# A hybrid attention and RG-LRU layer: a rewritten start, seven places for probabilities, and a quarter of the normed input made on POOL

## What was changed

It makes several edits together.

- x chunk 0 is issued first, and head 0's weights in two transfers right behind it, into a place of their own in `attn_mixT` (`w0`); VectorE casts one half and POOL the other (`pool_wqk0`). x chunk 1 follows, then constants and position terms, then the other chunks. The barrier on semaphore `start` goes; the small constants of ScalarE become a planned item, and the warm-up matmuls read a constant tile that POOL fills.
- The `wgate` pieces are loaded and cast in front of `wu`. POOL's order now comes from the plan.
- POOL makes the last quarter of each chunk of `hT` (`pool_h`), under a semaphore `hp`; whoever waited for four quarters waits for three and `hp` (`wait_h`).
- `pt` gets four more places in the parts of `attn_mixT` of heads 3 and 2. `places()` assigns each pair of steps the place unused the longest: of seven in heads 0 and 1, of five in head 2, of three in head 3.
- The first scores of a block wait for q; the keys and values of the block's own piece are waited for by halves, at the step that reads them.
- The plan has new costs, due steps and ranks. The rest of the program is as it was.

```diff
+def places():
+    last, out = [None] * 7, []
+    for p in range(NG // 2):
+        h = STEPS[2 * p][0] // 4
+        s = min(range(3 if h == 3 else 5 if h == 2 else 7), key=lambda i: -1 if last[i] is None else last[i])
+        out.append((s, last[s]))
+        last[s] = p
+    return out
+PLACE = places()
...
 def weight_pieces():
-    out = [("wqk", 0, c, 384) for c in range(8)] + [("wgate", c, 0, 512) for c in range(2)]
+    out = [("wgate", c, 0, 512) for c in range(2)]
...
 LAG = 0.25
-X_US = 2.4
-AHEAD = 16
+X_US = 1.9
+EARLY = {"u": 16, "gi": 8, "o": -8, "gr": -2, "attT": -2, "g": 16, "ones": 8, "onesE": 2, "q": 4, "v": -2}
+AHEAD = 22
 LRU_STEPS = 48
+LRU_FIRST = 92
 def plan():
...
-    lead = [-30, -30, -20, -8, 8, 20, 40, 56]
+    lead = [-24, -31, -34, -14, -8, 12, 42, 50]
     for c in range(8):
         before = XSLOT[c][1]
         for q in range(4):
-            add(("x", c, q), [("h", before, 3)] if before is not None else [], lead[c], X_US, "DMA")
+            add(("x", c, q), [("h", before, 2), ("hp", before)] if before is not None else [], c - 50, X_US, "DMA")
             add(("sq", c, q), [("x", c, q)], lead[c])
+            if c == 0 and q == 1:
+                add(("consts",), [("x", 0, 1)], lead[0])
+        if c == 0:
+            for half in range(2):
+                add(("w0", half), [("x", 0, 3)], -49.9, 2.8, "DMA")
+            add(("cast0", 0), [("w0", 0)], -39, 2.0, "DVE")
+            add(("cast", 0), [("w0", 1)], -39, 3.4, "POOL")
         add(("ones", c, 0), [("sq", c, 1)], lead[c] + 1)
         add(("ones", c, 1), [("sq", c, 3), ("ones", c, 0)], lead[c] + 1)
         add(("rt", c), [("ones", c, 1)], lead[c] + 1)
-        for q in range(4):
+        for q in range(3):
             add(("h", c, q), [("rt", c)], lead[c] + 1)
+        add(("hp", c), [("rt", c), ("cast", 0)], lead[c] + 1, 2.2, "POOL")
     for n in range(16):
         h, I = n // 4, n % 4
-        lo = NSTART[n - 1] + (12 if I == 0 else 0) if n else -30
-        hi = NSTART[n] - 6 if n else -20
+        if I == 0:
+            lo, hi = (NSTART[n - 1] + 36, NSTART[n] - 6) if n else (-36, -20)
+        else:
+            lo, hi = NSTART[n - 1] + 8 * I - 2, NSTART[n] + 8 * I - 4
...
         if G % 2:
-            add(("exp", G // 2), [("S", G), ("PV", G - 6) if G >= 6 else None], G, 0.19 + 2 * (512 - col0) * 0.00083,
-                "ACT")
+            gone = PLACE[G // 2][1]
+            add(("exp", G // 2), [("S", G), ("PV", 2 * gone + 1) if gone is not None else None], G,
+                0.19 + 2 * (512 - col0) * 0.00083, "ACT")
         before = ("po",) + ((n, 0) if m else (n - 1, 1))
-        add(("PV", G), [("exp", G // 2)] + ([("vev", n, 0), ("vev", n, 1)] if first else [])
-            + ([before + (1,)] if kb == 0 and G else []), G, (512 - col0) / 128 * 0.075, "PE")
+        add(("PV", G), [("exp", G // 2), ("vev", n, piece) if piece is not None else None,
+                        before + (1,) if kb == 0 and G else None], G, 0.04 + (512 - col0) / 128 * 0.058, "PE")
         if kb % 8 == 3 and kb // 8 == I or kb == 8 * I + 7:
-            add(("po", n, m, int(kb == 8 * I + 7)), [("PV", G), ("attb", n - 1) if n and m == 0 else None], G)
+            add(("po", n, m, int(kb == 8 * I + 7)), [("PV", G), ("attb", n - 1) if n and m == 0 else None], G, 0.85 + 0.2 * m)
...
-    add(("wu",), [("x", 7, 3), ("rstd", 1)], NSTART[2], 9.0, "POOL")
+    add(("wu",), [("x", 7, 3), ("rstd", 1), ("hp", 7)], NSTART[2], 10.0, "POOL")
...
             if name in ("S", "PV"):
-                return (1, 0 if name == "S" else 1)
-            if name in ("gr", "gi", "attT") or item[-1] == 1 and name in COST:
-                return (0, due) if due <= 0 else (2, due)
-            return (0, due) if due <= 0 else (2, due)
+                late = len(seen["S"]) - len(seen["PV"]) >= 10
+                return (1, int((name == "S") == late))
+            return (0, due) if due <= EARLY.get(name, 0) else (2, due)
         if eng[item] == "ACT":
             if name == "exp":
                 return (1, 0)
-            return (0, aim[item]) if 2 * len(seen["exp"]) - len(seen["PV"]) >= 2 else (2, aim[item])
+            early = 2 * len(seen["exp"]) - len(seen["PV"]) >= 0 and len(seen["S"]) - 2 * len(seen["exp"]) < 4
+            return (0 if early else 2, aim[item])
         if eng[item] == "DVE":
-            first = {"po": 0, "ubcopy": 1, "kev": 1, "vev": 1, "qev": 1, "attTev": 1, "oadd": 1, "conv": 2}
+            first = {"po": 0, "ubcopy": 0, "kev": 2, "vev": 0, "qev": 0, "attTev": 0,
+                     "conv": 2, "iiu": 4, "attb": 1, "gate": 2, "garg": 0}
             return (first.get(name, 3), aim[item])
         return (0, aim[item])
...
+        w0 = attn_mixT[:].rearrange("p g t -> p (g t)")[:, 2048:8192].bitcast(F32).rearrange("p (c n) -> p c n", n=384)
...
         pt = [sb(f"pt{i}", [128, 2, 512], BF) for i in range(3)]
+        pt += [attn_mixT[:, h, i * 1024:(i + 1) * 1024].rearrange("p (b t) -> p b t", t=512)
+               for h in (3, 2) for i in range(2)]
...
         def sp_program(e):
-            e.dma_start(out=cb_sb[:], in_=cbf[:, :]).then_inc(S["constb"], 16)
+            sp_x(e, 0, (0, 1))
             e.dma_start(out=pv[:], in_=pvec[:, :]).then_inc(S["const"], 16)
             e.dma_start(out=lam_sb, in_=lamv.rearrange("p (a d) -> p a d", d=64)).then_inc(S["const"], 16)
-            sp_x(e, 0)
-            sp_weights(e, 0, 2)
+            sp_x(e, 0, (2, 3))
+            for half in range(2):
+                e.dma_start(out=w0[:, 4 * half:4 * half + 4, :],
+                            in_=wqkv_v[0, :, 4 * half:4 * half + 4, :]).then_inc(S_w0[half], 16)
             sp_x(e, 1)
-            sp_weights(e, 3, 7)
+            e.dma_start(out=cb_sb[:], in_=cbf[:, :]).then_inc(S["constb"], 16)
             sp_aug(e, 0)
+            sp_aug(e, 1)
             sp_x(e, 2)
             sp_x(e, 3)
-            sp_aug(e, 1)
             sp_x(e, 4)
             sp_x(e, 5)
...
+        def pool_h(e, c):
+            e.wait_ge(S["rt"], c + 1)
+            e.tensor_tensor(out=hT[:, 6:8, c * 512:(c + 1) * 512], in0=xst[XSLOT[c][0]][:, 6:8, :],
+                            in1=rt[c % 2][:].unsqueeze(1).broadcast_to([128, 2, 512]),
+                            op=ALU.mult).then_inc(S["hp"], 1)
...
+            e.memset(Vr[:, :, :, 128:129], 1.0).then_inc(S["poolc"], 1)
+            pool_wqk0(e)
+            for name, *ix in ORDER["POOL"]:
+                if name == "hp":
+                    pool_h(e, *ix)
+                elif name == "rstd" and ix[0] < 15:
+                    pool_rstd(e, *ix)
+                elif name == "wu":
+                    pool_weights(e, *pieces_of("wgate"))
+                    pool_weights(e, *pieces_of("wu"))
+                elif name in ("wg", "wo"):
+                    pool_weights(e, *pieces_of(name))
+                elif name == "cast" and ix[0] > 0:
+                    pool_weights(e, *pieces_of("wqk", *ix))
             pool_weights(e, *pieces_of("wup", 0))
             pool_rstd(e, 15)
             pool_weights(e, pieces_of("wup", 1)[0], len(PIECES) - 1)
...
             I, p = n % 4, G // 2
             col0, diag = geom(I, kb)
             if m == 0 and kb == 0:
-                e.wait_ge(S["kev"], 2 * (n + 1))
                 e.wait_ge(S["qev"], n + 1)
                 e.wait_ge(S_aug[n % 2], 32 * (n // 2 + 1))
+            if m == 0 and kb in (8 * I, 8 * I + 4):
+                e.wait_ge(S["kev"], 2 * n + 1 + (kb - 8 * I) // 4)
             if p >= 2 and kb % 2 == 0:
                 e.wait_ge(S["exp"], p - 1)
             piece = n - I + kb // 8
             kT = KT[0:68, piece % NRING, m, kb % 8 * 128:(kb % 8 + 1) * 128]
             out = PS[p % 2][:, kb % 2, :]
             i = e.matmul(out[:, col0:512], lhsT=kT, rhs=QT[0:68, n % 2, m, col0:512], start=True, stop=not diag)
+            if G == 1:
...
-            if p >= 3:
-                e.wait_ge(S["pv"], 2 * p - 4)
-            e.activation(out=pt[p % 3][:, :, col0:512], in_=PS[p % 2][:, :, col0:512],
+            place, before = PLACE[p]
+            if before is not None:
+                e.wait_ge(S["pv"], 2 * before + 2)
+            e.activation(out=pt[place][:, :, col0:512], in_=PS[p % 2][:, :, col0:512],
                          func=AF.Exp).then_inc(S["exp"], 1)
...
+            e.wait_ge(S_w0[0], 16)
+            for c in range(4):
+                i = e.tensor_scalar(out=wqk_b[:, c, :], in0=w0[:, c, :], scalar1=pcol(PC_GMIX + c), scalar2=None,
+                                    op0=ALU.mult)
+            i.then_inc(S["wqk0d"], 1)
```

More of the change, by code:

```diff
@@ L44 @@
 NSTART = [STEPS.index((n, 0, 0)) for n in range(16)] + [NG]
-SEMS = ("const", "constb", "lamp", "poolc", "actc", "dvec", "start",
-        "sq", "ones", "ln", "rt", "h",
+def places():
[7 more added lines that the diff above has]
+PLACE = places()
+SEMS = ("const", "constb", "lamp", "poolc", "actc", "dvec",
+        "sq", "ones", "ln", "rt", "h", "hp",
```

(46 more changed lines are left out.)

121 lines of the change are left out of this document (54 added, 67 removed).

## The computation

```
h = rmsnorm(x, norm_mix_g)
q, k, v, u, g = split(h @ w_in, 5 parts of 512)
A = diff_attention(q, k, v)           # 4 heads, two causal softmax maps each, ALiBi,
                                      # map 0 minus lam times map 1, per-head RMSNorm
R = rg_lru(conv4(u)) * gelu(g)        # gates r and i from block-diagonal weights, scan over time
x = x + concat(A, R) @ w_out
x = x + relu(rmsnorm(x) @ w_up) ** 2 @ w_down
y = rmsnorm(x)
```

## The kernel as it stood

| | |
|---|---|
| median of 3 runs | 1213.78 us (1213.19 to 1215.53) |
| the profiled execution | 1214.76 us, span of its slowest core (core 4) 1213.7 us |
| spans of the 8 cores | 1207.1 to 1213.7 us |
| TensorE (PE) busy | 1084.5 us, 89% |
| VectorE (DVE) busy | 692.9 us, 57% |
| ScalarE (ACT) busy | 595.2 us, 49% |
| GpSimd (POOL) busy | 152.8 us, 13% |

### One profiled run, no edit

One profiled execution on the slowest core, in us unless ns is written; L12 is line 12 of the kernel. 1 busy time (PEld: TensorE's weight loads), 2 busy tenths in 40 slices (PEclk: granted clock), 3 DMA queues, 4 the chain that ended last, 5 costly groups with the idle time before them and its releaser, 6 DMA issues.

```text
span 1213.7 us, 22855 instructions; the slowest of 8 cores (1207.1 to 1213.7 us)
## 1 busy us (share of the span) xinstructions
PE 1084.5 (89%) x7464; PEld 603.0 (50%) x7464; DVE 692.9 (57%) x1371; ACT 595.2 (49%) x766; POOL 152.8 (13%) x220
## 2 busy tenths in 40 slices
PE   3778989898889789797899998999999999999994
PEld 1345646565556456565665543444444444444442
DVE  2575477778778887877843444543334344333456
ACT  3475777578797667887655642310230032013332
POOL 2000240000020000200031001520311032011000
PEclk7798989999899999999999989999999999999998
DMA  7951230000010000100048201640422052121016
GB/s 201 275 150 38 72 97 2 3 13 10 2 35 2 2 22 2 35 1 3 2 140 276 100 1 36 190 122 1 130 79 70 4 160 85 32 75 39 1 70 208
DMA packets 45953, 84.47 MB, mean 70 GB/s; under 512 B 4112, under 2 KB 8592, under 8 KB 45840
## 3 DMA queue, kind: packets, MB, share of 16 engines
q1 hardware_dynamic: 45840, 83.01, 22.2%
HBM read 74.61 MB, written 8.39 MB: 68 GB/s over the span
## 4 chain that ended last, share of the span: by engine, by line
PE 69%; DVE 14%; issue 6%; ACT 4%; DMA 4%; POOL 1%; SPq 1%; DVEq 1%; ACTq 0%; POOLq 0%
PE PS L842 18%; PE P L897 17%; PE P L678 6%; PE PS L662 6%; PE P L787 4%; PE P L693 4%; PE P L732 3%; PE P L719 3%; DVE area_l L1200 2%; DMA wst<-wqkv 2%; ACT pt L913 2%; PE P L752 2%; DVE hT L1324 2%; PE P L705 1%; DVE area_l L1229 1%
## 5 line engine op out<-in xcount | busy, mean ns | idle before, releaser
L913 ACT ACTIVATE pt<-PS 128x1024 bf16<-128x1024 f32 (+1 forms) x320 | 276.6, 893 | 134.3 <-PE P L678 81.1
L1043 ACT ACTIVATE QT<-PS 128x512 f32<-128x512 f32 x128 | 76.3, 597 | 310.2 <-PE PS L842 303.2
L662 PE MATMUL PS<-QT,KT 68*128 68x512 bf16 (+3 forms) x640 | 170.7, 354 | 30.6 <-ACT pt L913 28.9
L678 PE MATMUL P<-Vr,pt 128*128 128x129 bf16 x2176 | 174.0, 224 | 6.7 <-DVE att L1112 2.8
L678 PEld LDWEIGHTS P<-Vr,pt 128*128 128x128 bf16 x2176 | 146.1, 99 | 49.7 <-issue 13.6
L1370 DVE TENSOR_TENSOR hT<-P,hT 128x512 f32<-128x512 f32 x128 | 88.0, 691 | 120.3 <-PE P L897 120.3
L897 PE MATMUL P<-attn_mixT,Vr 128*128 128x512 bf16 x512 | 131.4, 379 | 1.9 <-DVE hT L1370 1.9
L897 PE MATMUL P<-lru_mixT,area_w 128*128 128x512 bf16 x512 | 131.4, 379 | 0.0
L842 PE MATMUL PS<-area_l,area_w 128*128 128x512 bf16 x512 | 111.2, 379 | 0.0
L662 PEld LDWEIGHTS PS<-QT,KT 68*128 68x128 bf16 x640 | 53.4, 99 | 76.7 <-issue 47.9
L609 POOL TENSOR_TENSOR sm<-sm,mhalf 128x4 f32<-128x4 f32 x16 | 18.0, 1126 | 520.5 <-DVE sm L1126 520.5
(11 more groups left out here) (113 smaller groups left out, 1375.2 us busy)
## 6 DMA issues: line engine op xcount, KB each, us to landing
wst<-wup SPq DMA_DIRECT2D x64, 256.0 KB, 3.2
wst<-wdn SPq DMA_DIRECT2D x64, 256.0 KB, 3.2
area_l<-xf SPq DMA_DIRECT2D x20, 512.0 KB, 12.1
hT<-xo SPq DMA_DIRECT2D x4, 2048.0 KB, 14.2
yT<-hT SPq DMA_DIRECT2D x16, 512.0 KB, 3.3
wst<-wqkv SPq DMA_DIRECT2D x32, 192.0 KB, 2.4
lru_mixT<-xf SPq DMA_DIRECT2D x8, 512.0 KB, 8.5
wst<-wout SPq DMA_DIRECT2D x16, 256.0 KB, 3.5
```

The costliest lines, as they stand in the source:

```text
L662: i = e.matmul(out[:, col0:512], lhsT=kT, rhs=QT[0:68, n % 2, m, col0:512], start=True, stop=not diag)
L678: i = e.matmul(PO[qi // 2][:, qi % 2, :], lhsT=pt[G // 2 % 3][:, G % 2, qi * 128:(qi + 1) * 128], rhs=Vr[:, piece % NRING, kb % 8, :], sta ...
L913: e.activation(out=pt[p % 3][:, :, col0:512], in_=PS[p % 2][:, :, col0:512], func=AF.Exp).then_inc(S["exp"], 1)
L1043: e.activation(out=sqm[ui % 2], in_=P[ui % 4][:], func=AF.Square).then_inc(S["upsq"], 1)
```

## Expected

TensorE was taken as nearest to full, with two queue-made holes in the opening and 62 us of idle spread through the middle. 26 us before block 2 plus 8 from places, off 1214.76, gave 1180 us; range 1163 to 1203.

## Measured

The edit saved 4.1% of the run time.

The changed kernel takes 1164.1 us (median of 4 runs, 1162.9 to 1165.8), the kernel before in the same runs 1214.2 us (1213.2 to 1215.5). The ratio is 0.9588, 95% interval 0.9571 to 0.9604: 50 us less. The profiled execution took 1163.39 us, its slowest core (core 5) 1162.3 us. 1180 was forecast, 34 us less. The range, 1163 to 1203, held the time by 1.1 us, but two terms of the sum were far off, in opposite directions. In some executions the cores of one die run at a lower granted clock and take longer; all times here leave those out, which for the kernel with three places leaves a single run.

What follows compares the result with a forecast made beforehand.

Steps and rivals of the forecast that it cites:

- the likeliest case: Whole kernel: 34 us gained, 26 up to block 2 and 8 in the middle, 1180 us; chance 0.46.
- the middle gives more: Rival, block 2 to 620 us: more TensorE idle time goes, 19 us instead of 8, 1169 us; chance 0.14.
- The arrival of x1: Start: x0, constants, head 0's weights and x1, 5.99 MB at 222 GB/s, are in at 28.1 us.
- First scores at 43.6 us: Start: from x1's arrival through squares, ones, rt, h1, q and copies to first scores, 16 us earlier than 59.57.
- `pool_h` at 2.2 us and turns: Each chunk's last quarter takes POOL 2.2 us; taking turns with VectorE, a chunk needs 5.9 us, 1 us later.
- the multiply on POOL hurts: Rival: VectorE waits 2.2 us in each chunk, 6 of the 26 us lost, places give nothing, 1193 us; chance 0.21.
- x6 at 58 us: Load queue: x6 waits behind `sp_aug(2)` for the first block's scores until about 58 us.
- The hole behind `wgate`: Before block 2: with `wgate` gone from in front of `rstd(0)`, TensorE's 12.9 us hole goes.
- Block 2 at 93.5 us: First scores of block 2, by TensorE's 47.2 us of work taking 49.9 after 43.6: 26 us earlier than 119.25.
- The places, 8 us: Middle: seven, five and three places for probabilities cut TensorE's 23.7 us of waits for exps by a third.
- The planner's new costs, priorities and aims ... taken as 0: All queues reordered by the plan: between none and 8 us either way, taken as 0.
- the replanned middle is worse: Rival: late k copies on VectorE hold fill banks, recurrent rows grow, 1229 us at 7 us a row; chance 0.09.

Runs made afterwards that it cites:

- the kernel with three places: The changed kernel with three places for probabilities in all heads, the order planned for them: 1190.5 us in a single run.

## Review

### Why the prediction held, and where its steps failed

The forecast was 34 us and the gain 50, inside the range. That the time fell inside it is in part luck: the start gave 13.7 us for 26 and the middle 35.7 for 8. Had the start given its 26, the time would have been about 1152 us, outside the range. 1164.1 us also lies below the likeliest case's own range, 1171 to 1190; the nearest case was the rival "the middle gives more", 1169 us at 0.14.

- **The arrival of x1** (28.1 us): within 1 us, last square at 28.94.
- **First scores at 43.6 us: wrong, 53.8.** The sum followed one chain, x1 to ones to rt to h1 to q, and left out what stands ahead of each link in TensorE's order. About 6 of the 10 us are the ones matmuls of chunk 1, behind POOL's cast and block 0's k and v. Another 2 each are the k piece of chunk 1 ahead of q and, ahead of the scores, the v piece with the ones of chunk 3. "Piecewise waits on kev and vev keep the second halves of k0 and v0 off this path" was wrong: the scores no longer wait for the copies, but the matmuls themselves still stand in front.
- **`pool_h` at 2.2 us and turns:** right in size. 2.34 us alone, 3.40 where it meets VectorE; three multiplies of VectorE and POOL's one take 5.65 us together, 5.9 in the sum. The likeliest case priced the loss at the 1 us by which h1 is later; taking the quarter back is worth 8 us, 4.5 of them ahead of the first scores. The rival "the multiply on POOL hurts" had this right in size (6 us) and its other half, that the places give nothing, wrong. By the lock that the Trainium skill states (SBUF — State Buffer, Who interferes with whom) the quarter buys VectorE nothing, and this case agrees: a multiply of VectorE went from 1.21 us to up to 3.38 beside POOL's.
- **x6 at 58 us: wrong, 70.7.** The queue was named and its wait too, but it was timed from first scores at 43.6 and 14 us for block 0; they came at 53.8 and it took 16. No hole of over 3 us was forecast. No single wait was longer, but two of 2.5 us for exps came, and 5 us of idle in 16, worth 4.4 us. Chunk 7's squares, forecast before 80 us, start at 89.9.
- **The hole behind `wgate`:** right. Alone it is worth 13.1 us (the kernel before without it), and the changed kernel has it back in part in the wait for x6.
- **Block 2 at 93.5 us: wrong, 105.5.** With the last quarter on VectorE and x6 early it is 92.1, but that is no proof of the sum: the first scores are then at 49.5 and not 43.6 us, and the stretch behind them takes 42.6 us where the sum has 49.9, with 41.7 us of TensorE's work for 47.2. The two errors cancel.
- **The places, 8 us:** right by themselves, 6.8 us in the kernel before, 5.0 of them from block 2 to the MLP by the medians of eight cores (600.8 and 595.8). With the new ranks they give about 26. The waits came as forecast, ScalarE's for PV 11.5 us (under 25) and TensorE's for exps 10.0 (under 18).
- **"The planner's new costs, priorities and aims ... taken as 0": this is the step that failed.** In the changed kernel the ranks are worth 46 us: VectorE's 37, ScalarE's 20, TensorE's choice between scores and PV 7, overlapping. Against the kernel before, the middle gained 35.7 us, and the places alone give 6.8 there, so some 29 us belong to what was taken as 0. How much of it the costs, aims, early allowances and the waits by halves give is open, as no run undoes them alone. I had read the 38 us of TensorE's idle time that is not waits for exps as many short waits without one cause. Four ranks of VectorE hold the largest part of the loss; whether they act through the bank held by the gelu gate is open.
- **The rival "the replanned middle is worse"** named late k copies and two banks, and had the sign wrong. The copies' ranks cost nothing measurable. A recurrent row takes 52.8 us and not 55.3, so the interval between square roots moved by 2.5 us, which the prediction had named, at over 2, as a sign of being wrong.

### What to carry to other kernels

Where engines run fixed orders, do not take the order as worth nothing: here four ranks of VectorE were worth 37 us on an engine busy only 78% of the middle. Measure how long each shared buffer is held before pricing engine time, and undo one rank at a time before calling the hold the cause. A chain's sum is a lower bound; add what stands ahead of each link in its engine's order, and look for a load queued behind a wait of another purpose. Places and orders pay together: 7 us for places alone, 26 with the orders that use them.

### What the runs showed of the hardware

- A multiply of 128x1024 with two SBUF inputs takes POOL 2.34 us alone and up to 3.40 beside VectorE's, and one of VectorE's 1.21 us takes up to 3.38. The Trainium skill (GPSIMD Engine Reference, Performance versus the Vector engine) had led to an estimate of 2.25 us.
- POOL's four tensor_scalars of 128x384, 0.58 us each at the least, took 5.12 and 6.30 us beside VectorE's multiplies; ScalarE did the same four in 2.14 us.
- From 76 to 92 us, where ScalarE's squares waited for one late chunk and TensorE was busy 11.0 of 16 us, TensorE's granted clock was 0.68 of 2.4 GHz, between stretches at 1.00. With the chunk issued earlier it was busy 13.3 us, at 0.89.
